# Two down tiles in free gate slots, two token rows between the last x tiles, weighted values in joined pairs, in a hybrid encoder layer on eight cores

## The chip, the cores and the metric

The kernel runs on the 8 cores of one Trainium2 chip. Each core computes the output of 128 of the 1024 tokens and needs the keys and values of all tokens before them, which it computes itself; the cores exchange nothing. The metric is the device time in microseconds of the slowest core.

## The reference

One layer of a streaming encoder over x (1024 tokens, 1024 channels), in float32:

```
h = rmsnorm(x);  proj = h @ w_in            # 2*256 conv, 256 pool, 3*512 q, k, v
y_conv = pointwise(silu(layernorm(dwconv31(a * sigmoid(gate)))))
y_pool = per-group map of (trailing mean over 2, 4, 8, 16 tokens - token) * scale
y_attn = stick-breaking attention, 8 heads of 64:
         A[t,s] = sigmoid(z[t,s]) * prod over s<j<t of (1 - sigmoid(z[t,j]))
x = x + concat(y_conv, y_pool, y_attn) @ w_out
val, gate = split(rmsnorm(x) @ ffn_up)      # 2 x 2816
x = x + (val * gelu(dwconv3(gate))) @ ffn_down
out = rmsnorm(x)
```

## The kernel before

Every engine has a program of its own, written out by hand in order, and waits on semaphores. A large product is made from three reduced ones (`three`, L516 on): both operands are split into a high part, rounded by ScalarE, and a low part, the difference, made by VectorE or GpSimd. So each weight tile passes DMA, ScalarE (`..._high`), VectorE or GpSimd (`..._low`), TensorE.

**Keys and rows.** SP loads the 8 key weight tiles (`wk`) and the 16 tiles of x transposed (`load_x`, 256 KB each, six slots of x_raw; a tile waits until its slot is read), then the 8 row tiles of x (`load_rows`, 512 KB each, xn_a and xn_b), then vecs, the weights of the own projections (own_w) and of the values (w_raw, w_raw_b, w_raw_c). ScalarE squares the rows (L870) after its last x tile; from the sums VectorE makes the factors diag, and TensorE spreads them over the partitions (L561, once between the keys of the second half, once between the own projections). VectorE's order is: row factors, first keys, second row factors, the low parts of five value weight tiles, of which w_raw_c is the last, then the second half of the keys (`keys_out`), which frees the PSUM banks of the own projections from the fifth on (L593).

**Jobs.** Values, attention and the mixers follow. The products that end in mixT share two PSUM banks by the parity of their place in the list JOBS: the value tiles V0 to V7, AV0 to AV3 (the attention's weights times the values of two heads, `weighted_values`, L692, 64 columns wide) and PW0, PW1 (`pointwise`, L674). A job may start when the one two places earlier is read out by ScalarE. `mix_rows(n)` (L732) then multiplies one of the 8 tiles of mixT with its rows of the output weights; the first two tiles' rows are kept beside the values (v_nat), the other six in wout, loaded once V7 is done. TensorE's order is AV0, PW0, AV1, output rows 0, PW1, AV2, output rows 1 and 2, AV3, output rows 3 to 7.

**FFN.** 22 tiles of 128 channels in groups of four (GRP), the last group (number 5) has tiles 20 and 21. TensorE goes per group through a gate pair (L761), the value projection (`val`), a second gate pair, transposes of the values (L790) and the down products. The gate weights lie in eight slots by tile modulo 8; tiles 16 to 21 take slots 0 to 5, and slots 6 and 7 are read for the last time by gate tiles 14 and 15. The down rows (512 KB each) lie in the four slots of down_raw, and a load waits until the tile four places before is split. ScalarE rounds a down tile (`down_high`, L1038), VectorE makes the low part of the first three of a group (`down_low`, L1295) and GpSimd that of the fourth (L512). Tiles 20 and 21 are split into the unused right half of val_hi and val_lo. At the end the gated values of the last group are multiplied (L1302), rounded (L1059) and their low part is made (L1305); TensorE then runs the last twelve matmuls, and the final norm follows.

The order of the last part on ScalarE is: round 16 and 17, gelu, round the gated values of group 4 (inner_hi), round 18 and 19, val_out, round 20 and 21. On VectorE: low part of 16, gated values of group 4 and their low part, low parts of 17, 18, 20, 21, gated values of group 5.

Of the kernel before, what the change touches and what calls it, by code (L numbers as in the profile page):

```python
# [16 lines left out]
F32 = mybir.dt.float32  # L17
# [58 lines left out]
JOBS = ["V0", "V1", "V2", "V3", "V4", "V5", "V6", "V7", "AV0", "PW0", "AV1", "PW1", "AV2", "AV3"]  # L76
# [7 lines left out]
EARLY = 2  # L84

# [5 lines left out]
def build(nc, io):  # L91
    out = io["out"]

    with ExitStack() as ctx:
# [195 lines left out]

        def wait_down_low(eng, f):

            g, n = divmod(f, GRP)
            if n < DOWN_V:
                eng.wait_ge(s["down_low_v"], DOWN_V * g + n + 1)
            else:
                eng.wait_ge(s["down_low_p"], (GRP - DOWN_V) * g + n - DOWN_V + 1)
# [40 lines left out]
        def _(sp):  # L338
# [37 lines left out]
            for n in range(KT + 1, 2 * KT):  # L376
                load_x(n)
            for t in range(TT):
                load_rows(t)
# [21 lines left out]
            def load_down(f):  # L401
                if f >= 4:
                    wait_down_low(sp, f - 4)
                load("down", f % 4, down_raw[f % 4], io["down_w"][f])
# [20 lines left out]
            for g in range(NG):  # L425
                for f in group_tiles(g):
                    load_down(f)
                if g + 2 < NG:
                    sp.wait_ge(s["val_low"], 4 * (g + 1))
                    load_val(g + 2)  # L430
                    sp.wait_ge(s["gate_ready"], 2 * (g + 1))
                    for f in group_tiles(g + 2):
                        load_gate(f)
            sp.wait_ge(y_done[1], 1)
# [6 lines left out]
        def _(pool):  # L441
# [67 lines left out]
            for g in range(NG):  # L509
                for f in group_tiles(g)[DOWN_V:]:  # L510
                    pool.wait_ge(s["down_high"], f + 1)
                    tt(down_part(1, f), quarters(down_raw[f % 4]), down_part(0, f).bitcast(F32),  # L512
                       ALU.subtract).then_inc(s["down_low_p"], 1)
# [3 lines left out]
        def _(pe):  # L517
# [220 lines left out]
            weighted_values(0)  # L738
            pointwise(0)
            weighted_values(1)  # L740
            mix_rows(0)
            pointwise(1)
            weighted_values(2)
            mix_rows(1)
            mix_rows(2)
            weighted_values(3)
# [98 lines left out]
        def _(act):  # L845
# [152 lines left out]
            mix_out("AV0", 4)  # L998
            mix_out("PW0", 0, bias=vcol("pw_b", 0))
            mix_out("AV1", 5)  # L1000
# [28 lines left out]
            def down_high(g, tiles=slice(0, GRP)):  # L1029
                for f in group_tiles(g)[tiles]:  # L1030
                    act.wait_ge(dma["down"][f % 4], 16 * (f // 4 + 1))
                    if f < GRP:
                        act.wait_ge(s["x1_ready"], KT // 2)
                    elif f < GRP * (NG - 1):
                        act.wait_ge(s["down_done"], f - GRP + 1)
                    else:
                        act.wait_ge(s["val_ready"], NG - 1)
                    A(down_part(0, f), quarters(down_raw[f % 4]), ACT.Copy).then_inc(s["down_high"], 1)  # L1038
# [26 lines left out]
            for g in range(NG - 1):  # L1065
# [3 lines left out]
                elif g < NG - 2:  # L1069
                    inner_high(g)  # L1070
                    down_high(g)
                else:
                    down_high(g, slice(0, 2))
                    gelu(2 * g + 2)
                    inner_high(g)
                    down_high(g, slice(2, GRP))
                    val_out(g + 1)
                    down_high(g + 1)
# [23 lines left out]
        def _(dve):  # L1102
# [189 lines left out]
            def down_low(g, tiles=slice(0, DOWN_V)):  # L1292
                for f in group_tiles(g)[tiles]:
                    dve.wait_ge(s["down_high"], f + 1)
                    tt(down_part(1, f), quarters(down_raw[f % 4]), down_part(0, f).bitcast(F32),  # L1295
# [35 lines left out]
            down_low(NG - 1)  # L1331
# [100 lines left out]
```

## Time and profile before

| what | value |
|---|---|
| timed runs | 275.93 and 312.83 us, median 294.38 |
| profiled execution | 278.98 us |
| its span on the slowest core (5) | 276.9 us |
| spans of the cores | 270.2 to 276.9 us |
| TensorE matmul busy | 264.9 us (96%), 1658 instructions |
| VectorE busy | 186.2 us (67%) |
| ScalarE busy | 142.5 us (51%) |
| GpSimd busy | 43.7 us (16%) |
| read from HBM | 58.49 MB, 213 GB/s over the span |

The span runs from the first to the last instruction of one core in the profiled execution; its own time is 2.1 us more than the span of its slowest core. PE is TensorE, DVE VectorE, ACT ScalarE, POOL GpSimd, SP the queue that issues nearly all DMAs. L12 is line 12 of the kernel. In the timeline a row has start, duration, engine, line, operation, what it writes and reads, the count, and in brackets the idle time of the engine before it and what ended it. Releasers are inferred, and "issue" is a wait for nothing that the profile shows.

### The profile page before, as it was taken

To read this page: it belongs to the slowest core of one execution; us is meant where nothing else is said; L and a number is where in the kernel's file an instruction comes from. 1 tells how busy PE (TensorE), PEld (TensorE's weight loads), DVE (VectorE), ACT (ScalarE), POOL (GpSimd) and SP (SyncE) were. 2 spreads that over 40 slices of the span, in tenths; PEclk is the share of its full clock that TensorE was granted. 3 is DMA by queue.
4 is the path that set the end of the run, shared out by engine and by line. 5 is a ranking of instruction groups with operands and counts; after the bars stand their busy time and mean duration, and the time that the engine had idled before them with its cause. 6 is when DMAs were issued, how large, how long until landed. Compare 5 with 4: busy or idle time off the path is not lost.

```text
span 276.9 us, 4206 instructions; the slowest of 8 cores (270.2 to 276.9 us)
## 1 busy us (share of the span) xinstructions
PE 264.9 (96%) x1658; PEld 230.2 (83%) x1658; DVE 186.2 (67%) x313; ACT 142.5 (51%) x224; POOL 43.7 (16%) x49
## 2 busy tenths in 40 slices
PE   8999999959999999999999999999999999999971
PEld 8788887959987778877889999889888988999850
DVE  0755518746869999995200359497887897879663
ACT  3755567616006376658541554392565447634543
POOL 1103500807053000000000030004012040040220
PEclk9999999996999999999999999999999999999999
DMA  6997999996102422122289599999999999680312
GB/s 135 297 235 233 254 281 302 348 322 226 71 0 76 154 76 99 54 76 76 78 233 380 200 359 255 334 399 305 315 349 311 322 337 324 220 302 3 107 46 76
DMA packets 18915, 59.29 MB, mean 214 GB/s; under 512 B 2000, under 2 KB 4432, under 8 KB 18256
## 3 DMA queue, kind: packets, MB, share of 16 engines
q1 hardware_dynamic: 18608, 58.75, 66.1%
q8 instruction: 13, 0.21, 0.3%
q10 hardware_dynamic: 288, 0.27, 0.3%
q14 instruction: 6, 0.05, 0.1%
HBM read 58.49 MB, written 0.52 MB: 213 GB/s over the span
## 4 chain that ended last, share of the span: by engine, by line
PE 89%; DVE 3%; ACT 2%; DMA 2%; issue 2%; POOL 1%; SPq 0%; ACTq 0%; DVEq 0%
PE psum L523 35%; PE psum L529 16%; PE psum L761 13%; PE psum L593 8%; PE psum L732 5%; PE psum L651 3%; PE psum L692 3%; PE psum L625 2%; DMA x_raw<-in_xT 2%; DVE val_lo L1295 2%; POOL xog L507 1%; PE psum L790 1%; DVE sum L1259 1%; PE psum L637 1%; ACT down_hi L1038 1%
## 5 line engine op out<-in xcount | busy, mean ns | idle before, releaser
L1249 DVE TENSOR_TENSOR val_lo<-val_raw,val_hi 128x1024 fp32r<-128x1024 f32 (+1 forms) x24 | 26.0, 1132 | 25.7 <-ACT val_hi L1014 25.7
L761 PE MATMUL psum<-x1g,gate_w 128*128 128x130 f32 x352 | 41.3, 275 | 0.0
L761 PEld LDWEIGHTS psum<-x1g,gate_w 128*128 128x128 f32 x352 | 40.6, 191 | 0.5
L512 POOL TENSOR_TENSOR down_lo<-down_raw_b,down_hi 128x1024 fp32r<-128x1024 f32 x5 | 15.4, 3074 | 83.2 <-ACT down_hi L1038 83.2
L593 PE MATMUL psum<-xog,own_w 128*128 128x160 f32 (+2 forms) x160 | 23.2, 311 | 3.1 <-issue 3.1
L523 PE MATMUL psum<-w_hi,x_hi 128*128 128x512 f32 x64 | 26.1, 407 | 0.0
L593 PEld LDWEIGHTS psum<-xog,own_w 128*128 128x128 f32 x160 | 22.9, 211 | 3.5 <-issue 3.3
L529 PE MATMUL psum<-x_hi,w_hi 128*128 128x512 f32 x64 | 24.6, 391 | 0.5 <-ACT x_hi L865 0.5
L523 PE MATMUL psum<-w_hi,x_lo 128*128 128x512 f32 x64 | 25.0, 391 | 0.0
L523 PE MATMUL psum<-w_lo,x_hi 128*128 128x512 f32 x64 | 25.0, 390 | 0.0
L529 PE MATMUL psum<-x_hi,w_lo 128*128 128x512 f32 x64 | 24.9, 389 | 0.0
L529 PE MATMUL psum<-x_lo,w_hi 128*128 128x512 f32 x64 | 24.9, 389 | 0.0
L1014 ACT ACTIVATE val_hi<-val_raw 128x1024 fp32r<-128x1024 f32 (+1 forms) x24 | 21.6, 978 | 0.0
L1223 DVE TENSOR_TENSOR_SCAN keep<-keep 128x1024 f32<-128x1024 f32 (+1 forms) x9 | 20.3, 2254 | 0.0
L1181 DVE SCALAR_TENSOR_TENSOR acc<-conv_u,vecs,acc 128x130 f32<-128x130 f32 x58 | 19.3, 398 | 0.0
L1045 ACT ACTIVATE hidden<-hidden 128x256 f32<-128x256 f32 x11 | 4.6, 417 | 27.8 <-DVE hidden L1286 27.8
L523 PE MATMUL psum<-val_hi,x_hi 128*128 128x512 f32 (+1 forms) x48 | 18.5, 386 | 0.0
L523 PE MATMUL psum<-val_hi,x_lo 128*128 128x512 f32 (+1 forms) x48 | 18.0, 376 | 0.0
L523 PE MATMUL psum<-val_lo,x_hi 128*128 128x512 f32 (+1 forms) x48 | 18.0, 375 | 0.0
L1115 DVE SCALAR_TENSOR_TENSOR x_lo<-x_raw,gains,x_hi 128x512 fp32r<-128x512 f32 x16 | 12.3, 785 | 8.4 <-ACT x_hi L865 8.3
L523 PE MATMUL psum<-down_hi,inner_hi 128*128 128x512 f32 x40 | 16.3, 407 | 0.0
L865 ACT ACTIVATE x_hi<-x_raw,gains 128x512 fp32r<-128x512 f32 x16 | 11.5, 726 | 8.8 <-DMA x_raw<-in_xT 8.7
(173 smaller groups left out, 525.7 us busy)
## 6 DMA issues: line engine op xcount, KB each, us to landing
gate_w<-in_gate_w SPq DMA_DIRECT2D x22, 512.0 KB, 13.4
val_raw<-in_val_w SPq DMA_DIRECT2D x5, 2048.0 KB, 13.2
down_raw_a<-in_down_w SPq DMA_DIRECT2D x12, 512.0 KB, 5.7
own_w<-in_own_w SPq DMA_DIRECT2D x10, 512.0 KB, 15.8
down_raw_b<-in_down_w SPq DMA_DIRECT2D x10, 512.0 KB, 6.8
x_raw<-in_xT SPq DMA_DIRECT2D x16, 256.0 KB, 8.0
wout<-in_wout SPq DMA_DIRECT2D x6, 512.0 KB, 11.7
wk_raw<-in_wk SPq DMA_DIRECT2D x8, 256.0 KB, 8.0
```

The lines of the kernel that those rows point to most:

```text
L512: tt(down_part(1, f), quarters(down_raw[f % 4]), down_part(0, f).bitcast(F32), ALU.subtract).then_inc(s["down_low_p"], 1)
L523: ins = mm(dst, lhs[a], rhs[b], start=(first and n == 0), stop=(last and n == 2), **check)
L529: return mm(bank[PAIRS * h + c].rearrange("p (t n) -> p t n", n=P), (w_hi, w_lo)[a][:, k, c * P:(c + 1) * P], (x_hi, x_lo)[b][:, HT * h:HT ...
L593: ins = mm(bank[own_bank(j)][:, 0:TAIL - t0], own_w[:, j % OWN_SLOTS, k, :], xog[:, k, t0:], start=(k == 0), stop=(k == KT - 1))
L732: ins = mm(bank[j // 2][:, (j % 2) * 256:(j % 2) * 256 + EXT], out_weights(n, j), mixT[:, k, :], start=(n == 0 and j % 2 == 0), stop=(n == ...
L761: ins = mm(bank[4 + m % 2][:, i * 256:i * 256 + EXT], gate_w[:, (f + i) % TT, k, :], x1g[:, k, :], start=(k == 0 and i == 0), stop=(k == K ...
L865: A(x_hi[:, HT * h:HT * (h + 1), k, :], x_raw[:, at % X_SLOTS, :].rearrange("p (t n) -> p t n", n=P), ACT.Copy, scale=gains[:, 0, k:k + 1] ...
L1014: A(val_hi[:, k, 0:n], val_raw[:, g % 2, k, 0:n], ACT.Copy).then_inc(s["val_high"], 1)
L1115: stt(x_lo[:, tiles, k, :], x_raw[:, X_POS[n] % X_SLOTS, :].rearrange("p (t n) -> p t n", n=P), gains[:, 0, k:k + 1], x_hi[:, tiles, k, :] ...
L1181: ins = stt(total, rows, w, total, ALU.mult, ALU.add)
L1223: own.done(nc.vector.tensor_tensor_scan(back, back, back, 1.0, ALU.mult, ALU.bypass))
L1249: tt(val_lo[:, k, 0:n], val_raw[:, g % 2, k, 0:n], val_hi[:, k, 0:n].bitcast(F32), ALU.subtract).then_inc(s["val_low"], 1)
```

## The change

Three things are reordered; the arithmetic stays.

- SP loads token rows 0 and 1 ahead of the last two x tiles (one ahead of each), in place of behind them.
- The job list and TensorE's order become AV0, AV1, PW0, output rows 0, PW1, output rows 1 and 2, AV2, AV3, output rows 3 to 7.
- Down tiles 20 and 21 are loaded into gate slots 6 and 7, behind the gate tiles of the last group. ScalarE rounds them behind the gelu of gate pair 10 and ahead of inner_hi and of tiles 18 and 19. GpSimd makes the low part of tile 20 and then that of 19, VectorE that of 21 only.

The diff, cut to its core:

```diff
...
 EARLY_BANKS = 3
 HT = TT // 2
 
-JOBS = ["V0", "V1", "V2", "V3", "V4", "V5", "V6", "V7", "AV0", "PW0", "AV1", "PW1", "AV2", "AV3"]
+JOBS = ["V0", "V1", "V2", "V3", "V4", "V5", "V6", "V7", "AV0", "AV1", "PW0", "PW1", "AV2", "AV3"]
 JOB = {name: n for n, name in enumerate(JOBS)}
 SIDE = ("POOL0", "LN_SUM", "POOL1", "LN_VAR")
 SIDE_BANK0 = 2
...
 MIX_JOB = ["PW0", "PW1", "POOL0", "POOL1", "AV0", "AV1", "AV2", "AV3"]
 MIX_ORDER = (2, 3, 4, 0, 5, 1, 6, 7)
 EARLY = 2
+
+
+LAST = GRP * (NG - 1)
+LAST_SLOT = 6
+DOWN_ORDER = list(range(LAST - 2)) + [LAST, LAST + 1, LAST - 2, LAST - 1]
 
 
 def group_tiles(g):
...
             else:
                 eng.wait_ge(s["z_read"], HEADS)
 
+        def wait_down_high(eng, f):
+
+            eng.wait_ge(s["down_high"], DOWN_ORDER.index(f) + 1)
+
+        def down_rows(f):
+
+            if f < LAST:
+                return down_raw[f % 4]
+            return gate_w[:, LAST_SLOT + f - LAST].rearrange("p k n -> p (k n)")
+
+        def wait_down_rows(eng, f):
+
+            if f < LAST:
+                eng.wait_ge(dma["down"][f % 4], 16 * (f // 4 + 1))
+            else:
+                slot = LAST_SLOT + f - LAST
+                eng.wait_ge(dma["gate"][slot], 16 * ((FT - 1 - slot) // TT + 2))
+
         def wait_down_low(eng, f):
 
             g, n = divmod(f, GRP)
-            if n < DOWN_V:
+            if f == LAST:
+                eng.wait_ge(s["down_low_p"], NG - 1)
+            elif f > LAST:
+                eng.wait_ge(s["down_low_v"], DOWN_V * (NG - 1) + f - LAST)
+            elif n < DOWN_V:
                 eng.wait_ge(s["down_low_v"], DOWN_V * g + n + 1)
+            elif g == NG - 2:
+                eng.wait_ge(s["down_low_p"], NG)
             else:
-                eng.wait_ge(s["down_low_p"], (GRP - DOWN_V) * g + n - DOWN_V + 1)
+                eng.wait_ge(s["down_low_p"], g + 1)
 
         def key_bank(b):
 
...
                     load_x(KT)
             for n in range(KT + 1, 2 * KT):
+                if n >= 2 * KT - 2:
+                    load_rows(n - 2 * KT + 2)
                 load_x(n)
-            for t in range(TT):
+            for t in range(2, TT):
                 load_rows(t)
...
             def load_down(f):
                 if f >= 4:
                     wait_down_low(sp, f - 4)
-                load("down", f % 4, down_raw[f % 4], io["down_w"][f])
+                load("down", f % 4, down_rows(f), io["down_w"][f])
 
 
             for t in range(TT - 1):
...
             wait_job_read_out(sp, "AV2")
             wait_job_read_out(sp, "AV3")
             load("fg", 0, fg[:], io["final_g"].to_broadcast((P, D)))
-            for g in range(NG):
+            for g in range(NG - 1):
                 for f in group_tiles(g):
                     load_down(f)
                 if g + 2 < NG:
...
                     sp.wait_ge(s["gate_ready"], 2 * (g + 1))
                     for f in group_tiles(g + 2):
                         load_gate(f)
+                if g == NG - 3:
+                    for f in group_tiles(NG - 1):
+                        slot = LAST_SLOT + f - LAST
+                        load("gate", slot, down_rows(f), io["down_w"][f])
             sp.wait_ge(y_done[1], 1)
             sp.dma_start(out[:, BANK:], fg[:, BANK:]).then_inc(dma["y"][1], 16)
             for h in range(2):
...
                 pool.wait_ge(s["x1_added"], b + 1)
                 tt(x1sq[:, 2 * b:2 * b + 2, 0:EXT], x1T[:, 2 * b:2 * b + 2, :], x1T[:, 2 * b:2 * b + 2, :],
                    ALU.mult).then_inc(s["x1_squared"], 1)
-            for g in range(NG):
-                for f in group_tiles(g)[DOWN_V:]:
-                    pool.wait_ge(s["down_high"], f + 1)
-                    tt(down_part(1, f), quarters(down_raw[f % 4]), down_part(0, f).bitcast(F32),
-                       ALU.subtract).then_inc(s["down_low_p"], 1)
+            def down_low(f):
+                wait_down_high(pool, f)
+                tt(down_part(1, f), quarters(down_rows(f)), down_part(0, f).bitcast(F32),
+                   ALU.subtract).then_inc(s["down_low_p"], 1)
+
+            for g in range(NG - 2):
+                down_low(GRP * g + DOWN_V)
+            down_low(LAST)
+            down_low(LAST - 1)
 
 
         @block.tensor
...
                         ins.then_inc(s["x1_ready"], 1)
 
             weighted_values(0)
+            weighted_values(1)
             pointwise(0)
-            weighted_values(1)
             mix_rows(0)
             pointwise(1)
-            weighted_values(2)
             mix_rows(1)
             mix_rows(2)
+            weighted_values(2)
             weighted_values(3)
             for n in range(3, KT):
                 mix_rows(n)
...
 
             values_out(7)
             mix_out("AV0", 4)
+            mix_out("AV1", 5)
             mix_out("PW0", 0, bias=vcol("pw_b", 0))
-            mix_out("AV1", 5)
             mix_out("PW1", 1, bias=vcol("pw_b", 1))
             mix_out("AV2", 6)
             mix_out("AV3", 7)
...
 
             def down_high(g, tiles=slice(0, GRP)):
                 for f in group_tiles(g)[tiles]:
-                    act.wait_ge(dma["down"][f % 4], 16 * (f // 4 + 1))
+                    wait_down_rows(act, f)
                     if f < GRP:
                         act.wait_ge(s["x1_ready"], KT // 2)
                     elif f < GRP * (NG - 1):
                         act.wait_ge(s["down_done"], f - GRP + 1)
                     else:
                         act.wait_ge(s["val_ready"], NG - 1)
-                    A(down_part(0, f), quarters(down_raw[f % 4]), ACT.Copy).then_inc(s["down_high"], 1)
+                    A(down_part(0, f), quarters(down_rows(f)), ACT.Copy).then_inc(s["down_high"], 1)
 
             def gelu(m):
 
...
                 else:
                     down_high(g, slice(0, 2))
                     gelu(2 * g + 2)
+                    down_high(g + 1)
                     inner_high(g)
                     down_high(g, slice(2, GRP))
                     val_out(g + 1)
-                    down_high(g + 1)
                 if g < NG - 2:
                     gelu(2 * g + 2)
                     val_out(g + 1)
...
 
             def down_low(g, tiles=slice(0, DOWN_V)):
                 for f in group_tiles(g)[tiles]:
-                    dve.wait_ge(s["down_high"], f + 1)
-                    tt(down_part(1, f), quarters(down_raw[f % 4]), down_part(0, f).bitcast(F32),
+                    wait_down_high(dve, f)
+                    tt(down_part(1, f), quarters(down_rows(f)), down_part(0, f).bitcast(F32),
                        ALU.subtract).then_inc(s["down_low_v"], 1)
 
             def inner_out(g):
...
                     val_low(g + 2, (0, 1))
                     gate_taps(2 * g + 3)
                     val_low(g + 2, (2, 3))
-            down_low(NG - 1)
+            down_low(NG - 1, slice(1, 2))
             inner_out(NG - 1)
 
             fg_0, fg_1 = fg[:, 0:BANK], fg[:, BANK:]
```

## Rows read from the trace of the kernel before

**Rows 1.** cores view: span and mean granted TensorE clock
```profile
core 1: 272.7 us, clock 0.996
...
core 5: 276.9 us, clock 0.986
```
**Rows 2.** TensorE's wait at L593 on core 1: us in total, times, longest
```profile
PE psum L593 <- issue: 1.6, 1, 1.6
```
**Rows 3.** timeline, core 5, 59 to 63 us: start, us, engine, line [idle before]
```profile
59.97 0.63 ACT L859 ACTIVATE w_hi<-w_raw_c 128x512 fp32r<-128x512 f32 x1 [3.33 <-DMA w_raw_c<-in_wv]
...
62.03 2.21 PE L593 MATMUL psum<-xog,own_w 128*128 128x160 f32 x7 [3.11 <-issue]
```
**Rows 4.** busy time by stretch, core 5; last three: granted clock, DMA share, GB/s
```profile
24.00:28.00 4.00, 4.00 (x19) 3.32 (x18) 2.35 (x4) 2.87 (x5) 2.77 (x4) 1.00 0.53 159
...
32.00:52.00 20.00, 20.00 (x90) 16.36 (x89) 8.83 (x25) 14.11 (x26) 2.39 (x2) 1.00 1.00 299
...
62.00:68.00 6.00, 5.97 (x24) 6.00 (x25) 3.79 (x8) 4.22 (x9) 4.60 (x4) 0.52 0.67 220
```
**Rows 5.** timeline, core 5, 24 to 43 us: SP, VectorE, TensorE
```profile
24.24 2.21 SPq L340 DMA_DIRECT2D x_raw<-in_xT  x2
...
31.43 0.98 DVE L1115 SCALAR_TENSOR_TENSOR x_lo<-x_raw,gains,x_hi 128x512 fp32r<-128x512 f32 x1 [0.88 <-ACT x_hi L865]
...
42.98 0.73 PE L561 MATMUL psum<-diag,ones_r 128*128 128x512 f32 x2
```
**Rows 6.** chain that ended last, core 5, in order of time: start, us, what
```profile
7.46 35.68 PE psum L529 x156
...
142.56 0.64 PE psum L674 x4
143.20 1.93 PE psum L692 x32
145.13 1.98 PE psum L732 x16
147.12 0.45 PE psum L674 x4
...
149.49 3.77 PE psum L732 x32
```
**Rows 7.** wout: its six DMAs on core 5; landing on core 1; landing on core 4
```profile
L340 SPq DMA_DIRECT2D wout<-in_wout x6: 327/476/571, 140.7 to 143.1; - x6
...
DMA to landing us min/median/max: 9.0/11.7/13.6
...
DMA to landing us min/median/max: 9.6/12.1/14.2
...
DMA to landing us min/median/max: 6.2/8.4/13.3
```
**Rows 8.** timeline, core 5, 255 to 269 us: ScalarE, VectorE, TensorE
```profile
255.67 0.40 ACT L1045 ACTIVATE hidden<-hidden 128x256 f32<-128x256 f32 x1
...
264.37 1.06 ACT L1038 ACTIVATE val_hi<-down_raw_a 128x1024 fp32r<-128x1024 f32 x1 [1.91 <-DMA down_raw_a<-in_down_w]
...
259.28 0.69 DVE L1305 TENSOR_TENSOR inner_lo<-inner,inner_hi 128x512 fp32r<-128x512 f32 x1 [0.70 <-ACT inner_hi L1059]
...
261.03 1.22 DVE L1295 TENSOR_TENSOR down_lo<-down_raw_b,down_hi 128x1024 fp32r<-128x1024 f32 x1
262.49 4.23 DVE L1295 TENSOR_TENSOR val_lo<-down_raw_a,val_hi 128x1024 fp32r<-128x1024 f32 x2 [0.24 <-ACT val_hi L1038]
...
268.07 0.50 PE L523 MATMUL psum<-val_hi,inner_hi 128*128 128x512 f32 x1 [1.56 <-DVE inner_lo L1305]
```
**Rows 9.** timeline, core 5: low parts of down tiles on GpSimd and on VectorE
```profile
206.42 2.83 POOL L512 TENSOR_TENSOR down_lo<-down_raw_b,down_hi 128x1024 fp32r<-128x1024 f32 x1 [16.39 <-ACT down_hi L1038]
...
261.23 3.27 POOL L512 TENSOR_TENSOR down_lo<-down_raw_b,down_hi 128x1024 fp32r<-128x1024 f32 x1 [15.88 <-ACT down_hi L1038]
...
205.81 1.22 DVE L1295 TENSOR_TENSOR down_lo<-down_raw_b,down_hi 128x1024 fp32r<-128x1024 f32 x1
```

## The prediction, made before the change was run

> **What bounds the kernel now.** I read the spans of the cores first, then TensorE's waits, then the stretches in which these fall, and last the timeline of the end. The page gives TensorE 96% of the span, so only three things can move the time: time in which TensorE stands, time in which it runs at a lower clock, and seams between unlike matmuls. The profiled core 5 took 276.9 us at a granted clock of 0.986, core 1 took 272.7 at 0.996 [rows 1], and the fastest core 270.2 by the page. TensorE's waits name one place: L593, the own projections, 1.6 us on core 1 [rows 2] and 3.11 on core 5 [rows 3]. What lies behind it is in [rows 3] too: ScalarE rounds the value weights in w_raw_c only when their DMA has landed, at 59.97, after 3.33 us idle; VectorE's w_lo of it stands ahead of the second half of the keys in program order; the first keys free the bank that TensorE takes at 62.03, so landing plus 2.06 is TensorE's start. On core 5 the stall cost more than itself: in 62 to 68 us the granted clock was 0.52, the 1.2 GHz level for nearly all of it [rows 4], which is (1 - 0.52) x 6 = 2.9 us. Core 1's stall of 1.6 us left its clock at 0.996. The other stall stands at the end, 1.56 us ahead of the last twelve matmuls [rows 8].
>
> The profiled execution took 278.98 us, 2.1 more than its span. The two timed runs are 275.93 and 312.83, so their median, 294.38, is a mean of unlike values; I forecast against 275.93, which by the same 2.1 is a slowest core of about 273.8: one like core 1, without core 5's lost clock.
>
> **1. Two token rows ahead of the last x tiles.** No work is added; two DMAs of 512 KB are issued one and two places earlier. SP issues the last two x tiles from 24.24 to 26.45 [rows 5], each after a wait for a free slot, and the rows came only behind them. Meanwhile the DMAs run dry: 159 GB/s in 24 to 28 us against 299 in 32 to 52 [rows 4], and the 4 us lack (299 - 159) x 4 = 0.56 MB, which is 1.9 us at 299. The two rows, 1 MB, can fill that. Everything queued behind them, w_raw_c at the end, comes earlier by 0 (if the memory itself was the limit in those 4 us) to 1.9 us. I take 1.5, as the deficit itself is in the row and the second row is issued only in the middle of it. Core 1's stall of 1.6 then goes to about 0.1. Core 5's 3.1 goes to 1.6, which on core 1 cost no clock: 1.5 + 2.9 = 4.4 us there.
> The price is later x tiles. A row of 512 KB takes 1.7 us at 299 GB/s, so the last tile, whose low part was made at 31.43 to 32.41 [rows 5], moves by up to 3.4, to 35.8. TensorE needs it 33 matmuls (3 + 21 + 9) ahead of the row factors at 42.98 [rows 5], and one matmul is 35.68/156 = 0.229 [rows 6]: at 35.4. So it is hidden, or costs 0.4 at the far end. I take 0. The squares on ScalarE now stand behind an x tile that comes later, but two of the rows are there by then; their result had to be there for 42.98 too and comes no later.
>
> **2. The weighted values in joined pairs.** The chain shows each piece [rows 6]: weighted values 1.93, the pointwise map 0.64 behind them and 0.45 behind output rows, one output row tile 1.98 behind them, and two 3.77, of which the first stands behind them too. So a full-width piece behind weighted values pays 0.64 - 0.45 = 0.19, and one tile alone is (3.77 - 0.19)/2 = 1.79. Four such seams become two: 0.38 us. The seam into weighted values isn't shown alone: 16 pairs at 0.45/4 = 0.1125 would be 1.80, so it is 0 to 0.13, twice 0.26. I take 0.6 of 0.38 to 0.64. AV1 now needs the other bank at once, but that one belonged to V7, for which AV0 waits anyway; PW0 and PW1 need outputs of ScalarE from at least 1.9 us before.
> **What is new is a wait.** Output row tile 2 moves ahead of AV2, and it is the first that reads from wout. Its transfer is issued behind V7, at 140.7, as before [rows 7]. Before the change TensorE came to it at 149.49 + 1.98 = 151.5. The first weighted values begin at 142.56 - 1.93 = 140.63, and now it comes at 140.63 + 3.76 (two, one seam less) + 0.64 + 1.79 + 0.45 + 1.79 = 149.1, or 8.4 us after the issue. The first of the six landed 6.2 us after issue on core 4, 9.0 on core 5 and 9.6 on core 1 [rows 7]. So TensorE would stand 0 on core 4, 0.6 on core 5 and 1.2 on core 1, with AV2, AV3 and all output rows behind it, and nothing there gives that back. Bounds 0 to 1.2, value 0.9, the mean of the two slow cores, which set the time.
>
> **3. The last two down tiles in gate slots 6 and 7.** Four things change. Their DMAs go out behind the last gate tiles and no longer wait until tiles 16 and 17 are read; the down tiles queued behind them on SP waited for slots anyway. ScalarE rounds tiles 20 and 21 right behind gelu(10), which began at 255.67 and took 0.40 [rows 8]: 256.0 to 258.0, in an idle stretch, since its next work, inner_hi, waits for the gated values and ended only right ahead of the inner_lo at 259.28; its wait of 1.91 for the DMA at 264.37 goes. GpSimd makes tile 20's low part from 257.1. VectorE has one of the two left.
> The price depends on how GpSimd and VectorE exclude each other. VectorE's low part of tile 20 started at 262.49, and with the next it took 4.23, though one takes 1.22 [rows 8]; its releaser was done, but GpSimd ran tile 19 from 261.23 to 264.50 [rows 9]. GpSimd's own record holds a wait too: it ends 2.25 behind the end of the VectorE operation under way at its start (261.03 + 1.22 = 262.25), and in [rows 9] 2.22 (207.03 to 209.25). By that, one unhindered is about 2.4 and not 2.83 to 3.27. By the Trainium skill (SBUF — State Buffer, "Who interferes with whom") VectorE with two inputs in SBUF and a reading GpSimd exclude each other for whole instructions; the rows agree.
> So: GpSimd has tile 20 from 257.1 to 259.5. inner_lo of group 4, at 259.28 [rows 8], is held by 0.1. VectorE's tiles 17 and 18 end at 262.3, as before. GpSimd's tile 19 waits for that and ends at 264.5, as before. VectorE's tile 21 is held until then and ends at 265.6 in place of 266.72. The gated product, its rounding and low part follow as before (268.07 - 266.72 = 1.35), and TensorE starts at 266.95. That is 1.1 us, and 0.4 of the stall stays. Bounds: 0.3 (rival B) and 1.56, the whole stall.
>
> **Sum**, for a core like core 1: -1.5 - 0.6 + 0.9 - 1.1 = -2.3; 275.93 becomes 273.6. A core like 5 goes from 276.9 by -4.4 - 0.6 + 0.6 - 1.1 = -5.5 to 271.4, or 273.5 with the 2.1; against its own 278.98 that is 2%. The forecast is **273.5 us**, 0.9% under 275.93.
>
> **The rivals.**
> A, slower: the wait for wout decides. It starts to cost once the first landing is over 8.4 us behind its issue, and from 8.4 + 0.6 + 1.1 + 1.5 = 11.6 on the kernel is slower than before. For it: the lag was 9.6 on core 1, and its median over six was higher; against: six tiles share that median. At a lag of 11.6 the stall is 3.2, as long as the one that halved core 5's clock: 275.93 - 3.2 + 3.2 + 2.9 = 278.8.
> B, the lock bites: if GpSimd really needs 2.85 from its start, tile 20 runs to 259.95, inner_lo ends at 260.5 and VectorE's tile 18 comes to start behind GpSimd's tile 19. Then tile 18 is ready only at 264.9, TensorE stands 1.5 ahead of it and starts the last twelve near 267.8: gain 0.3 in place of 1.1, total 273.6 + 0.8 = 274.4. For it: 2.83 stands in the record. Against: both ends tied to VectorE's. By the Trainium skill, same section, whoever starts first has the lock for its whole instruction: with GpSimd's tile 19 at 261.23 ahead of VectorE's tile 18 that gives this 274.4, and with it behind, as the rows have it, 273.6.
> C, all terms clean: no wait for wout, stall at L593 gone, seams at 0.64: and the whole last wait too: -1.6 - 0.64 - 1.5 = -3.7, 272.2; where the runs before hold cores like core 5, this is over 2% faster.
> D, the rows bring nothing (the memory is the limit): -0.6 + 0.9 - 1.1 = -0.8, 275.1.
>
> **How the numbers follow.** Forecast 0.45, A 0.08, B 0.15, C 0.2, D 0.12. The range 271.2 to 277.0 takes in B, C and D and leaves A above it. A measurement of this kernel tells some 2% from no change. Faster by over 2% means under 270.4 against 275.93, or under 273.4 if the runs before are like the profiled one: half of C and some of the forecast, 0.2. Slower by over 2%, over 281.4: the far end of A, 0.04. Within 2%: 0.76.
>
> **What would show it.** Right, step by step: L593's wait under 0.5 us on cores like 1, no stretch near 0.5 clock at 62 us, over 230 GB/s in 24 to 28; a new wait of TensorE of 0.3 to 1.2 us on L732 at the first wout tile; two of the four seams gone; VectorE's tile 21 held by GpSimd's tile 19; the last wait 0.3 to 0.6. Wrong: a stall ahead of down tile 18, a wait of TensorE for the last x tiles near 35 us, or GpSimd's tile 20 longer than 2.6 us with nothing on VectorE.

## The result and the profile after

The changed kernel takes 274.75 us in the median (29 runs) against 277.0 (28 runs) of the kernel before: a ratio of 0.9931, 95% interval 0.9913 to 0.995. Here and below a median is over all runs, while a ratio leaves out runs in which one die ran at a lowered clock or that took over 1.5% more than the fastest of their kernel, so the two need not agree to the tenth. The ratio is 1.9 us of 277, or 0.7%: real, and within the 2% that count as no difference. The forecast was 273.5 us, 0.9% under 275.93.

The cores of the profiled execution, to be read against [rows 1]:

```profile
core 0: 269.5 us, clock 0.997
...
core 2: 270.7 us, clock 0.998
...
core 5: 269.2 us, clock 0.994
core 6: 272.1 us, clock 0.999
core 7: 269.1 us, clock 0.994
```

There are two kinds of core still, 269.1 to 269.5 us (cores 0, 3, 5, 7) and 270.7 to 272.1 (1, 2, 4, 6), but no clock under 0.994. TensorE's waits tell the kinds apart. First core 6 (the slowest, three rows), then core 2 (two rows), then core 0 (two rows); columns as in [rows 2]:

```profile
PE psum L568 <- ACT x_hi L904: 1.6, 1, 1.6
PE psum L771 <- DMA wout<-in_wout: 1.4, 1, 1.4
PE psum L562 <- DVE down_lo L1334: 1.1, 1, 1.1
...
PE psum L771 <- DMA wout<-in_wout: 1.9, 1, 1.9
...
PE psum L562 <- DVE inner_lo L1344: 0.5, 1, 0.5
...
PE psum L562 <- DVE down_lo L1334: 1.1, 1, 1.1
...
PE psum L632 <- issue: 0.8, 1, 0.8
```

- The wait ahead of the fifth own projection ([rows 2, 3]: 1.6 and 3.11 us) is now L632. It stood on five cores before (0.4 to 3.1 us) and stands on one now, at 0.8.
- A new wait for wout (L771) stands on cores 1, 2, 4 and 6: 1.0, 1.9, 1.4 and 1.4 us. These are the four slow cores.
- The first line is a wait for an early x tile (L568), which ends at 7.8 to 8.1 us: 0.8, 2.1 and 1.6 us on cores 1, 4 and 6. It is not new (1.4, 2.0 and 1.5 us on cores 1, 3 and 7 of the kernel before, ended at 7.4 to 8.1 us), and nothing in the change touches it. On the two slowest cores it is longer than the wait for wout, so wout explains only about half of their distance from 269.2.
- The last wait of [rows 8], 1.56 ahead of the last twelve matmuls, is gone on seven cores, and one of 1.1 to 1.2 for a down tile's low part has come there. Core 2 alone shows what the forecast had, 0.5 ahead of the last twelve.

The DMAs of core 5, by stretch, against [rows 4] (159 and 299 GB/s):

```profile
24.00:28.00 4.00, 4.00 (x19) 3.30 (x19) 3.66 (x5) 2.42 (x4) 3.40 (x4) 1.00 0.98 301
32.00:52.00 20.00, 20.00 (x92) 16.67 (x91) 9.71 (x25) 14.01 (x27) 3.12 (x4) 1.00 1.00 316
```

In 24 to 28 us they now move 301 GB/s: the idle stretch is filled. On all eight cores the DMAs are busy for 0.95 to 1.03 of it, but they move 194 GB/s on core 0, the one that still waits at L632, and 247 to 304 on the others. In the chain of core 6, to be read against [rows 6], the wait for wout is a piece of its own:

```profile
134.90 9.74 DMA wout<-in_wout
...
144.69 2.05 PE psum L771 x16
146.74 3.71 PE psum L731 x64
150.46 9.13 PE psum L771 x80
```

The transfer issued at 134.90 lands 9.74 us later, and only then does output row tile 2 start, at 144.69. Two weighted values joined take 3.71, not 2 x 1.93.

The tail, VectorE and GpSimd on core 6, the same stretch as [rows 8, 9], and behind it core 2:

```profile
253.46 0.69 DVE L1341 TENSOR_TENSOR inner<-psum,hidden 128x512 f32<-128x512 f32 x1 [0.89 <-PE psum L829]
254.85 1.02 DVE L1344 TENSOR_TENSOR inner_lo<-inner,inner_hi 128x512 fp32r<-128x512 f32 x1 [0.70 <-ACT inner_hi L1098]
255.80 1.21 DVE L1334 TENSOR_TENSOR down_lo<-down_raw_a,down_hi 128x1024 fp32r<-128x1024 f32 x1
256.93 3.41 DVE L1334 TENSOR_TENSOR down_lo<-down_raw_b,down_hi 128x1024 fp32r<-128x1024 f32 x1
260.26 1.21 DVE L1334 TENSOR_TENSOR val_lo<-gate_w,val_hi 128x1024 fp32r<-128x1024 f32 x1
...
252.92 2.40 POOL L546 TENSOR_TENSOR val_lo<-gate_w,val_hi 128x1024 fp32r<-128x1024 f32 x1 [11.01 <-ACT val_hi L1077]
256.80 2.46 POOL L546 TENSOR_TENSOR down_lo<-down_raw_b,down_hi 128x1024 fp32r<-128x1024 f32 x1 [1.47 <-ACT down_hi L1077]
...
260.39 0.50 PE L562 MATMUL psum<-down_hi,inner_hi 128*128 128x512 f32 x1 [1.12 <-DVE down_lo L1334]
```

```profile
254.24 0.76 DVE L1344 TENSOR_TENSOR inner_lo<-inner,inner_hi 128x512 fp32r<-128x512 f32 x1 [0.70 <-ACT inner_hi L1098]
...
256.06 1.21 DVE L1334 TENSOR_TENSOR down_lo<-down_raw_b,down_hi 128x1024 fp32r<-128x1024 f32 x1
257.19 3.43 DVE L1334 TENSOR_TENSOR val_lo<-gate_w,val_hi 128x1024 fp32r<-128x1024 f32 x1
...
252.06 2.39 POOL L546 TENSOR_TENSOR val_lo<-gate_w,val_hi 128x1024 fp32r<-128x1024 f32 x1 [11.78 <-ACT val_hi L1077]
256.18 3.36 POOL L546 TENSOR_TENSOR down_lo<-down_raw_b,down_hi 128x1024 fp32r<-128x1024 f32 x1 [1.73 <-ACT down_hi L1077]
```

GpSimd's tile 20, with VectorE idle at its start, takes 2.40 us, as the prediction worked out. On core 6 it holds inner_lo (1.02 in place of 0.69), VectorE comes to tile 18 at 256.93, 0.13 behind GpSimd's tile 19 at 256.80, and takes 3.41 us in place of 1.21; TensorE stands 1.12 us ahead of down tile 18. On core 2 VectorE is 0.12 ahead (256.06 against 256.18), takes 1.21, and its tile 21 is held instead (3.43 us).

### The profile page after: what moved, and what is told of

It reads as the page before. It is cut to its first block, busy times and chain, and to the rows that moved or that the text cites. A ratio compares the mean times of both kernels' runs of the same rounds, so it can differ in the third digit from the quotient of the medians.

```text
span 272.1 us, 4206 instructions; the slowest of 8 cores (269.1 to 272.1 us)
## 1 busy us (share of the span) xinstructions
PE 261.0 (96%) x1658; PEld 227.0 (83%) x1658; DVE 186.9 (69%) x312; ACT 141.5 (52%) x224; POOL 43.8 (16%) x50
## 4 chain that ended last, share of the span: by engine, by line
PE 84%; DVE 6%; DMA 6%; ACT 2%; issue 1%; SPq 0%; ACTq 0%; DVEq 0%
PE psum L562 35%; PE psum L568 16%; PE psum L800 12%; PE psum L632 7%; PE psum L771 4%; DMA wout<-in_wout 4%; DVE down_lo L1334 3%; PE psum L690 3%; PE psum L664 2%; DMA x_raw<-in_xT 2%; DVE val_lo L1288 2%; PE psum L731 1%; PE psum L829 1%; DVE inner_lo L1344 1%; PE psum L676 1%
## 5 line engine op out<-in xcount | busy, mean ns | idle before, releaser
L568 PE MATMUL psum<-x_hi,w_hi 128*128 128x512 f32 x64 | 24.6, 391 | 1.6 <-ACT x_hi L904 1.6
L568 PE MATMUL psum<-x_lo,w_hi 128*128 128x512 f32 x64 | 24.9, 389 | 0.0
L568 PE MATMUL psum<-x_hi,w_lo 128*128 128x512 f32 x64 | 24.9, 389 | 0.0
L546 POOL TENSOR_TENSOR down_lo<-down_raw_b,down_hi 128x1024 fp32r<-128x1024 f32 x5 | 13.4, 2675 | 71.2 <-ACT down_hi L1077 71.2
L632 PEld LDWEIGHTS psum<-xog,own_w 128*128 128x128 f32 x160 | 20.0, 190 | 0.2
L632 PE MATMUL psum<-xog,own_w 128*128 128x160 f32 (+2 forms) x160 | 20.1, 287 | 0.0
L1220 DVE SCALAR_TENSOR_TENSOR acc<-conv_u,vecs,acc 128x130 f32<-128x130 f32 x58 | 19.4, 399 | 0.0
L562 PE MATMUL psum<-val_hi,x_hi 128*128 128x512 f32 (+1 forms) x48 | 18.5, 386 | 0.0
```

The lines of the kernel that those rows point to most:

```text
L546: tt(down_part(1, f), quarters(down_rows(f)), down_part(0, f).bitcast(F32), ALU.subtract).then_inc(s["down_low_p"], 1)
L562: ins = mm(dst, lhs[a], rhs[b], start=(first and n == 0), stop=(last and n == 2), **check)
L568: return mm(bank[PAIRS * h + c].rearrange("p (t n) -> p t n", n=P), (w_hi, w_lo)[a][:, k, c * P:(c + 1) * P], (x_hi, x_lo)[b][:, HT * h:HT ...
L632: ins = mm(bank[own_bank(j)][:, 0:TAIL - t0], own_w[:, j % OWN_SLOTS, k, :], xog[:, k, t0:], start=(k == 0), stop=(k == KT - 1))
L1220: ins = stt(total, rows, w, total, ALU.mult, ALU.add)
```

## The experiments

Eleven kernels ran. Ratios are to the kernel before on the same chip.

**Each part undone.** First the token rows behind the last x tiles again:

```diff
-                if n >= 2 * KT - 2:
-                    load_rows(n - 2 * KT + 2)
                 load_x(n)
-            for t in range(2, TT):
+            for t in range(TT):
```

> The changed kernel with the two token rows behind the last x tiles again, as before. Theory (the rows fill an idle stretch of the DMAs and so take away the stall of TensorE ahead of the fifth own projection): the stall of 0.8 to 3 us at L632 is back on three to five of the cores, the DMAs of those cores move under 240 GB/s in 24 to 28 us, and the kernel is 1 to 1.5 us slower than the changed one, near 276. Rival (the stall comes and goes with the neighbour's traffic, whatever the order): the stall is no more frequent than in the changed kernel, where one core of eight has 0.8 us, and the time stays at 274.7.

Measured: 276.79 us, ratio 1.0006 (0.9975 to 1.0037), so the gain of the whole change is gone. The own projection waits on cores 3, 4 and 7, for 1.9, 1.2 and 1.0 us. Core 3, its waits and two stretches:

```profile
PE psum L630 <- issue: 1.9, 1, 1.9
...
24.00:28.00 4.00, 4.00 (x20) 3.30 (x19) 3.49 (x5) 3.23 (x6) 3.33 (x5) 1.00 0.61 163
60.00:66.00 6.00, 5.14 (x26) 5.17 (x27) 4.43 (x9) 3.39 (x7) 3.77 (x3) 0.72 0.90 275
```

163 GB/s in 24 to 28 us, and behind the stall of 1.9 us a granted clock of 0.72 over 6 us, which is another 1.7 us ((1 - 0.72) x 6): this core took 274.4. So the rows remove a stall and, at times, a lowered clock behind it. w_raw_c lands at 54.5 to 58.8 us here and at 54.5 to 56.2 in the changed kernel: the early cores gain nothing, the late ones 2 to 3 us. The theory holds. Against the rival, that the stall comes by chance, the other kernels below speak too: in the seven profiles with two rows ahead and the keys in their old place, counting the changed kernel, it stands on 6 of 56 cores, at 0.2 to 1.2 us, and in the three without rows ahead on 15 of 24, at 0.4 to 3.1. So it is rarer and shorter, not wholly gone.

**The weighted values in their old order** (job list, TensorE's order and ScalarE's read-outs):

```diff
...
             weighted_values(0)
+            pointwise(0)
             weighted_values(1)
-            pointwise(0)
             mix_rows(0)
             pointwise(1)
+            weighted_values(2)
             mix_rows(1)
             mix_rows(2)
-            weighted_values(2)
             weighted_values(3)
...
```

> The changed kernel with the weighted values, the job list and ScalarE's read-outs in their old order. Theory (joined pairs save two seams, some 0.6 us, and bring a wait for wout of 1.0 to 1.9 us on the cores that lag): the wait on L771 is gone on all cores, the way from the first weighted values to the third output row is longer by 0.6 us plus the moved pieces, and the slowest core gains 0.4 to 1.2 us: 274.0. Rival (the wait only takes the place of another that comes later anyway, as in the transfers of the gate weights): the slowest core is 0.6 us longer than in the changed kernel, 275.3.

Measured: 273.8 us, ratio 0.9899 (0.985 to 0.9948), no wait on wout on any core, spans 269.4 to 271.4. From the first weighted values to the last output row it is 23.77 us on every core, as in the kernel before; in the changed kernel 23.08 where nothing waits, 24.38 to 25.2 where wout is late. So the two seams (changes between the 64-wide and the full-width matmuls) are worth 0.69 us, and the wait takes more than that from the cores that set the time. That the joined pairs lose on balance rests on the spans; the intervals of the two ratios overlap.

**The joined pairs alone**, on the kernel before:

> The kernel before with the joined pairs alone. Theory (two seams saved, 0.69 us, and a wait for wout of 0.3 to 2.5 us on the cores that lag, which are the ones that set the time): 0 to 0.8 us slower than the kernel before, 277.0 against 276.6; the wait stands on three to five cores. Rival (the forecast's sum, -0.6 + 0.9 with the wait on few cores): not to be told from the kernel before, and the wait on one core or none.

Measured: 278.03 us, ratio 1.0013 (0.9975 to 1.0052). The wait for wout stands on cores 1, 3, 5 and 7, at 0.7 to 1.1 us, and 0.3 on core 4. No gain and no measurable loss, though the seams save their 0.69 us on all cores (23.08 us where nothing waits).

**The tail as before**, that is, the kernel before with the rows and the pairs of the change and nothing of the down tiles:

> The kernel before with the token rows and the joined pairs of the change, and the last down tiles as before. Theory (the change of the tail is worth 0.4 us where GpSimd takes tile 19 ahead of VectorE's tile 18, and 1.1 where it is the other way round): 0.4 us slower than the changed kernel on most cores, a last wait of 1.6 us back, 275.2. Rival of the prediction (1.1 us everywhere): 275.9.

Measured: 275.47 us, ratio 0.9958 (0.9927 to 0.9989), the last wait back at 1.6 to 2.0 us on all cores. Against 0.9931 the change of the tail is worth 0.3%, 0.7 us, with intervals that overlap. The trace is sharper: from the gated values of group 4 to ScalarE's last operation it is 15.8 to 16.2 us here and in the kernel before, and 15.35 to 15.4 in the changed one on seven cores; on core 2 it is 14.75. To the end of the span it is 19.0 to 19.4, 18.5 to 18.7, and 17.85 on core 2.

**Output row tile 2 behind the second pair**, both pairs still joined:

```diff
             mix_rows(1)
-            mix_rows(2)
             weighted_values(2)
             weighted_values(3)
-            for n in range(3, KT):
+            for n in range(2, KT):
```

> The changed kernel with output row tile 2, the first that reads wout, moved behind the second pair of weighted values; both pairs stay joined. Theory (the wait on L771 is a plain loss, since the wout tile lands 1 to 1.9 us after TensorE asks for it and is there 3.7 us later): the wait is gone on all cores, both savings stand, and the slowest cores gain 1.0 to 1.9 us: 273.4. Rival (the cores that wait are those that lag in the memory, and they lose the time in another place): the spans of the slow cores stay at 272.

Measured: 273.06 us, ratio 0.9869 (0.9826 to 0.9911), all spans 269.2 to 270.3. Core 5, whose first wout tile landed 10.2 us behind its issue, in its chain:

```profile
141.02 1.79 PE psum L771 x16
142.81 3.71 PE psum L731 x64
146.53 10.92 PE psum L771 x96
```

The pieces stand end to end (141.02 + 1.79 is 142.81, and 3.71 more is 146.52), and wout is asked for at 146.53, with no wait. The wait was a plain loss, and moving one call takes it away.

**GpSimd asks later.** GpSimd's tile 19 waits for VectorE's tile 17, so that VectorE's tile 18 comes first:

```diff
             down_low(LAST)
+            pool.wait_ge(s["down_low_v"], DOWN_V * (NG - 2) + 2)
             down_low(LAST - 1)
```

> The changed kernel; GpSimd asks for tile 19 only once VectorE has done tile 17, so that VectorE's tile 18 comes first. Theory (the order of two requests 0.14 us apart decides where the tail stalls): VectorE's tile 18 takes 1.2 us on all eight cores in place of 3.4 on seven, the stall of 1.12 us ahead of down tile 18 is gone, one of 0.4 to 0.9 stands ahead of the last twelve matmuls, and from the gated values of group 4 to the end it is 17.9 to 18.1 us in place of 18.5: 0.5 us less, 274.2. Rival (GpSimd's access makes VectorE slower whatever the order, or the stall only moves on whole): the tail stays at 18.5.

Measured: 275.74 us, ratio 0.9922 (0.9888 to 0.9956): not to be told from the changed kernel. Core 3, VectorE, GpSimd and TensorE's wait:

```profile
254.40 1.21 DVE L1335 TENSOR_TENSOR down_lo<-down_raw_b,down_hi 128x1024 fp32r<-128x1024 f32 x1
255.53 3.41 DVE L1335 TENSOR_TENSOR val_lo<-gate_w,val_hi 128x1024 fp32r<-128x1024 f32 x1
...
254.55 3.31 POOL L546 TENSOR_TENSOR down_lo<-down_raw_b,down_hi 128x1024 fp32r<-128x1024 f32 x1 [1.76 <-DVE down_lo L1335]
...
PE psum L563 <- DVE inner_lo L1345: 0.7, 1, 0.7
```

Tile 18 takes 1.21, and the wait has moved to ahead of the last twelve matmuls: 0.7 us on seven cores, 0.5 on core 0. But tile 21 ends at the same distance from the gated values as without the edit (258.94 - 250.92 = 8.02; 261.47 - 253.46 = 8.01 on core 6 of the changed kernel): three operations that exclude each other took as long in either order. What the order changes is only whether TensorE has its work behind the wait or ahead of it. ScalarE's last operation ended 0.4 us earlier (15.0 us behind the gated values, 15.35 to 15.4 in the changed kernel), but from there to the end it was 3.4 to 3.7 us on all cores, not 3.1 to 3.3. So the theory is half right, and where the 0.3 us at the very end come from is open.

**Tile 19 on VectorE**, GpSimd having only tile 20:

```diff
             down_low(LAST)
-            down_low(LAST - 1)
...
-                    down_low(g, slice(1, DOWN_V))
+                    down_low(g, slice(1, GRP))
```

with TensorE's waits counted to match.

> The changed kernel with tile 19's low part on VectorE, so that GpSimd has only tile 20. Theory (the lock, not VectorE's own work, holds the tail): VectorE does tiles 17, 18, 19 and 21 back to back in 4.7 us from 255.8, no operation of it is stretched but inner_lo of group 4, TensorE has no stall over 0.2 us in the tail, and it takes 17.4 us in place of 18.5; 273.6. Rival (VectorE is then the bound, 1.2 us more work for it on the path): the tail stays at 18 us or more, with a stall of TensorE for VectorE's tile 21 or the last inner_lo.

Measured: 274.93 us, ratio 0.9882 (0.9839 to 0.9926), from four of its six runs. In its profile core 5 lost clock behind waits of 1.9 us for an x tile and 2.5 us for wout, neither touched by the edit; the tail is read from core 1:

```profile
251.59 1.04 DVE L1344 TENSOR_TENSOR inner_lo<-inner,inner_hi 128x512 fp32r<-128x512 f32 x1 [0.70 <-ACT inner_hi L1098]
252.55 1.21 DVE L1334 TENSOR_TENSOR down_lo<-down_raw_a,down_hi 128x1024 fp32r<-128x1024 f32 x1
253.69 2.35 DVE L1334 TENSOR_TENSOR down_lo<-down_raw_b,down_hi 128x1024 fp32r<-128x1024 f32 x2
255.96 1.21 DVE L1334 TENSOR_TENSOR val_lo<-gate_w,val_hi 128x1024 fp32r<-128x1024 f32 x1
...
258.04 0.42 DVE L1344 TENSOR_TENSOR inner_lo<-inner,inner_hi 128x256 fp32r<-128x256 f32 x1 [0.54 <-ACT inner_hi L1098]
...
249.68 2.40 POOL L546 TENSOR_TENSOR val_lo<-gate_w,val_hi 128x1024 fp32r<-128x1024 f32 x1 [11.01 <-ACT val_hi L1077]
```

Four low parts back to back, none stretched, no wait of TensorE over 0.2 us in the tail on any core, and 17.1 us from the gated values to the end (17.4 expected) where the changed kernel has 18.5 and the one before 19.0. VectorE has 1.2 us more to do and ends tile 21 at 257.17, 6.98 us behind the gated values, where the changed kernel has 8.01: the exclusion, not the load, held the tail. The tail is read from the traces; in the times it is not clear of noise, as the interval overlaps that of the changed kernel.

**Both edits together**, the late output row tile and tile 19 on VectorE:

> Output row tile 2 behind the second pair and tile 19 on VectorE together. Theory: both gains stand beside each other, as they lie 100 us apart: no wait on L771, a tail of 17.4 us, spans of 268 to 269 us on all cores, 272.0. Rival (the cores then differ by the memory at the start alone, which takes back part): 272.8 or more.

Measured: 273.08 us, ratio 0.9838 (0.9789 to 0.9887). No wait for wout, a tail of 17.1 to 17.4 us. Seven cores took 267.2 to 269.3, and core 6 271.3, which had waited 2.2 us for an x tile at 8.7 us and lost clock behind it. The median is over both expectations, 272.0 and 272.8, which speaks for the rival; the ratio, 272.5 on a kernel before of 277.0, lies between them.

**Four rows ahead of four x tiles**, in place of two and two:

> The changed kernel with four token rows, one ahead of each of the last four x tiles. Theory (two rows already fill the idle stretch: the DMAs are busy 0.95 to 1.03 of 24 to 28 us): nothing more to gain, and the last x tile comes some 2 to 3 us later, at 35.5 to 36.5, so that TensorE stalls for it by 0.3 to 1.5 us; 275.5. Rival (room is left ahead of 24 us): w_raw_c lands earlier than at 55.3 to 56.2 and the time is 274.7 or less.

Measured: 279.29 us, ratio 1.0085 (1.0054 to 1.0116), slower than the kernel before. Core 3:

```profile
PE psum L568 <- DVE x_lo L1154: 3.9, 2, 2.4
...
35.52 0.75 DVE L1154 SCALAR_TENSOR_TENSOR x_lo<-x_raw,gains,x_hi 128x512 fp32r<-128x512 f32 x1 [1.77 <-ACT x_hi L904]
38.70 0.98 DVE L1154 SCALAR_TENSOR_TENSOR x_lo<-x_raw,gains,x_hi 128x512 fp32r<-128x512 f32 x1 [2.43 <-ACT x_hi L904]
```

The last x tile's low part was made at 38.70 (31.43 in [rows 5], 31.6 to 32.9 in the changed kernel), TensorE stood 3.9 us for two x tiles, and five cores ran at a lowered clock in 34 to 46 us. Against the changed kernel the loss is 1.5%, 4.3 us, where 0.8 was expected. The slack of the x tiles is what bounds how many rows may pass them: the forecast put TensorE's need at 35.4, and with two rows the last low part was done at 33.9 at most in the changed kernel, and at 35.5 on one core of the kernel with the pairs in their old order, without a wait there.

**VectorE's place in line.** Rows undone, and the low part of w_raw_c behind the second half of the keys:

```diff
-            for k in range(KT, KT + W_SLOTS):
+            for k in range(KT, KT + W_SLOTS - 1):
                 w_low(k)
             keys_out(1, ROW_BANK)
+            w_low(KT + W_SLOTS - 1)
```

> The changed kernel with the token rows behind the x tiles as before, and on VectorE the low part of w_raw_c moved from ahead of the second half of the keys to behind it. Theory (the stall at the fifth own projection is VectorE's place in line behind that one late transfer, not a want of own_w): w_raw_c lands at 55 to 59 us as it did with the rows undone, yet the wait ahead of the fifth own projection is gone or under 0.3 us on all cores, and the time is that of the changed kernel, 274.7. Rival (own_w or the keys themselves are late): a stall of 1 us or more stays there on two to four cores, 276.5.

Measured: 274.66 us, ratio 0.9909 (0.9876 to 0.9943). Core 3, where w_raw_c lands latest; ScalarE, then VectorE:

```profile
59.75 0.63 ACT L896 ACTIVATE w_hi<-w_raw_c 128x512 fp32r<-128x512 f32 x1 [3.69 <-DMA w_raw_c<-in_wv]
...
57.49 2.48 DVE L1193 TENSOR_TENSOR kT<-psum,rstd_row 128x512 f32<-128x512 f32 x4
60.41 0.69 DVE L1145 TENSOR_TENSOR w_lo<-w_raw_c,w_hi 128x512 fp32r<-128x512 f32 x1 [0.43 <-ACT w_hi L896]
```

The transfer is as late as on core 5 of the kernel before (59.75 against 59.97), yet the keys (kT) are out from 57.49, and no core waits at the own projections. This settles the cause: not own_w, but the order on VectorE. Core 0 of this run shows what rival A describes, at a lag of 10.9 us; its wait, and the stretch behind it:

```profile
PE psum L769 <- DMA wout<-in_wout: 2.6, 1, 2.6
...
146.00:150.00 4.00, 4.00 (x29) 3.77 (x30) 0.00 (x0) 0.00 (x0) 0.00 (x0) 0.57 0.98 327
```

2.6 us for wout, and behind it 4 us at a clock of 0.57; that core took 274.5.

**All three edits** on the changed kernel, the late row tile, tile 19 on VectorE and the keys first:

> Output row tile 2 behind the second pair, tile 19 on VectorE, and the low part of w_raw_c behind the second half of the keys. Theory (with the rows in place that stall is already gone or 0.4 us on one core in eight): no more than 0.3 us better than without the last edit, 272.8; what is left between the cores is the wait for the first x tile at 6 to 9 us. Rival (the stall still sets the slowest core of many executions that the one profile does not show): 272.2 or less.

Measured: 271.83 us (271.17 to 273.13), ratio 0.9801 (0.9757 to 0.9846), spans 267.2 to 269.0. It beats both kernels, by 2.0% and 1.3%. The first of these is as large as the 2% that count as a difference, and its interval reaches to either side of it. That the time is under 272.2 speaks for the rival, but its interval overlaps that of the kernel without the last edit, so what the last edit adds is open.

## Why the prediction came out, and where it missed

**What bounded the kernel: one wait overlooked.** Besides the stall at the end, the forecast says that TensorE's waits name one place, L593. The same view of core 1 has 1.4 us for an early x tile, and cores 3 and 7 have 2.0 and 1.5. That wait is left out of the sum rightly, as the change does not touch it, but it is part of what sets the slowest core, before and after.

**The stall at the own projections: right.** It went from five cores to one, the idle stretch was filled (301 GB/s on core 5, over 230 foretold; 194 on core 0), no clock was lost there, and the cause, w_raw_c ahead of the keys on VectorE, was shown by an edit of its own. The size was 1.5 us taken from a range of 0 to 1.9. Undoing the part cost 0.75% of the ratio, some 2 us; the lowered clock that came back on single cores (1.7 us on core 3) may be the rest, but no run shows it apart. The x tiles stayed hidden (33.9 at the latest against 35.4), as forecast, with a margin that four rows used up.

**The seams: right,** 0.6 forecast, 0.69 measured.

**The wait for wout: right in place and kind, low in size.** The forecast said 0.9 in a range of 0 to 1.2, on lags of 6.2 to 9.6 us; measured were 1.0 to 1.9 on four cores, at lags of 9.3 to 10.2. The mis-sized term is this 0.9: it rests on the choice to take the mean of two slow cores of one execution, where the time is set by the worst of eight in each. So the pairs were forecast at +0.3 and gave about +0.9, by the ratios of 0.9931 and 0.9899.

**The tail: the step that failed.** It said that inner_lo of group 4 is held by 0.1, that VectorE's tiles 17 and 18 end as before, and that GpSimd's tile 19 waits for that. That was so on core 2 of the profile, and there the tail gave its 1.1 us (17.85 to the end, 19.0 before). On the seven others inner_lo was held by 0.33, tile 18 came 0.1 us behind GpSimd's tile 19, and rival B ran: a stall ahead of down tile 18 of 1.12 (1.5 forecast) and the last twelve earlier by 0.4 (0.3 forecast; 10.2 us from the gated values before, 9.84 after), not by 1.1. GpSimd's 2.4 us, on which I had rejected B, was right; what was wrong was the 0.8 us between GpSimd's start and the gated values. It follows from ScalarE's gelu, which began 2.22 us ahead of the gated values on core 5 of the kernel before (255.67 to 257.89), the one core that I read. On the seven others it began 1.96 to 1.98 ahead; core 6 of the kernel before, ScalarE and VectorE:

```profile
249.35 0.42 ACT L1045 ACTIVATE hidden<-hidden 128x256 f32<-128x256 f32 x1
...
251.33 0.69 DVE L1302 TENSOR_TENSOR inner<-psum,hidden 128x512 f32<-128x512 f32 x1 [0.88 <-PE psum L790]
```

By the forecast's own steps, GpSimd then starts its tile 20 at 257.1 - 255.67 = 1.43 behind the gelu, so 0.55 ahead of the gated values, and ends it 1.85 behind their start. inner_lo comes 1.39 behind it and is held until then, by up to 0.46 (0.33 was measured). With the 0.33, VectorE comes to tile 18 at 3.14 + 0.33 = 3.47, behind GpSimd's tile 19 at 3.34 (261.03 and 261.23 less 257.89 in [rows 8, 9]): that is the order of rival B. So the trace of the kernel before pointed to B on seven cores and to the forecast's order on one, and the changed kernel has just that (the gelu 2.22 ahead on core 2, 1.95 to 2.00 on the others). B deserved most of the chance, and the miss was to read one core of eight.

By the Trainium skill (SBUF — State Buffer, "Who interferes with whom") the port pair that VectorE and GpSimd share is an exclusive lock that the first to issue has for its whole instruction, and an instruction of VectorE with at most one input in SBUF does not contend for it. The traces agree: VectorE took 3.41 us where it asked 0.13 behind GpSimd and 1.21 where it asked 0.12 ahead, and the gated product, whose other input is in PSUM, took 0.69 us amid GpSimd's 2.40.

**The sum** was -2.3 us and the result -1.9. By the kernels with one part undone the rows gave about 2.1 in place of 1.5, the pairs lost 0.9 in place of 0.3, and the tail gave 0.7 in place of 1.1 (0.4 by the last twelve). The errors of the rows and of the pairs, 0.6 each, cancel, so part of the agreement is luck. Taking the intervals of both ratios together, each of these differences is known to some 1.0 us on either side, that of the pairs to 1.5. Most of the gap between 273.5 and 274.75 is the base: 275.93 was one run of a kernel whose median over more is 277.0.

## What to carry to other kernels

When a piece of work is moved ahead, ask what it is the first to read: here the seams of two joined pairs gave 0.69 us and the first tile read from a late buffer took 1.0 to 1.9 back, and moving one call behind the pair kept the first without the second. Before an order of two engines is forecast, read the margin on every core of the trace: 0.25 us of difference on one core in eight hid the rival that came true. VectorE and GpSimd did not work side by side where both read their operands from SBUF and VectorE read two: giving GpSimd less made the tail 1.4 us shorter, though VectorE then did more. Before a transfer is hurried, look at what stands in line behind its consumer; putting the work that others wait for first helped as much.

## What the runs showed of the hardware

A wait of TensorE can cost more than itself, and two waits of one length did not cost the same: behind 1.9 us at the own projections the granted clock was 0.72 over 60 to 66 us, behind 2.6 us for wout 0.57 over 146 to 150, which is the 1.2 GHz level for most of it, while behind 1.9 us for wout on core 2 of the changed kernel it stayed at 1.00, and so it did behind 2.4 us at the own projections on core 4 of the kernel with the joined pairs alone. At one and the same place, the early x tile, 2.1 us on core 4 of the changed kernel left it at 1.00 over 9 to 13 us, and 2.2 us on core 6 of the kernel with both edits took it to 0.61. The lag of one 512 KB transfer, issued at the same place of the program, ranged from 6.2 to 10.9 us between cores and runs, and the slow cores of the changed kernel's profile are those that drew a late one, or a late x tile besides. VectorE's and GpSimd's low parts, which read two operands from SBUF, did not overlap in effect: the second ended nearly a full run behind the end of the first, 1.08 us for VectorE (1.21 unhindered) and 2.25 to 2.27 for GpSimd (2.40 unhindered). The record of the second holds its wait, so its duration there is not what it costs alone.
